# A two-layer hybrid decoder: the steps of the opening of layer 0 in another order

**Profiler page.** The page is one execution under the profiler, slowest core; times in us unless marked ns, Lnnn a source line. Parts: engine busy times, 40 slices in busy tenths (PEclk is TensorE's granted clock), DMA queues, the critical chain, the costliest instruction groups (busy, mean ns, idle before and its releaser), DMA issues.

```text
span 1057.5 us, 19369 instructions; the slowest of 8 cores (1045.0 to 1057.5 us)
## 1 busy us (share of the span) xinstructions
PE 806.1 (76%) x6808; PEld 396.1 (37%) x6900; DVE 669.4 (63%) x1362; ACT 464.8 (44%) x736; POOL 116.5 (11%) x165
## 2 busy tenths in 40 slices
PE   1277876766877887968999785786788878777994
PEld 0033533443433443323445442444434444222441
DVE  1264587857789765544583576874788874744475
ACT  2351341452545566754224134344355456656232
POOL 1010000006320010101000000002522000100000
PEclk9779987997998999989999897797899889988998
DMA  9985173200001174899988353320000044796164
GB/s 212 236 146 140 61 159 41 41 4 8 2 1 21 46 169 64 142 237 194 259 217 204 110 84 97 41 40 5 8 1 17 6 121 140 95 222 195 51 239 161
DMA packets 85822, 112.09 MB, mean 106 GB/s; under 512 B 10144, under 2 KB 55392, under 8 KB 84704
## 3 DMA queue, kind: packets, MB, share of 16 engines
q1 hardware_dynamic: 55472, 72.67, 24.0%
q0 software_dynamic: 30256, 38.18, 22.7%
HBM read 105.32 MB, written 26.91 MB: 125 GB/s over the span
## 4 chain that ended last, share of the span: by engine, by line
PE 54%; DVE 16%; issue 12%; ACT 10%; DMA 4%; SPq 3%; DVEq 1%; ACTq 0%; POOLq 0%
PE ps L709 25%; PE ps L1087 10%; PE ps L715 4%; DVE s_F L1577 3%; SPq L2331 3%; DVE s_wch L1577 3%; PE ps L737 2%; DMA s_F<-xT 2%; PE ps L835 1%; ACT L1251 1%; DVE s_F L1585 1%; PE ps L892 1%; DMA s_F<-c_rope 1%; ACT s_F L1256 1%; DMA s_mix<-cv 1%
## 5 line engine op out<-in xcount | busy, mean ns | idle before, releaser
L709 PE MATMUL ps<-s_hnT,s_wch 128*128 128x512 bf16 x1468 | 388.9, 417 | 49.1 <-ACT s_qb L1256 17.3
L709 PEld LDWEIGHTS ps<-s_hnT,s_wch 128*128 128x128 bf16 x1536 | 152.5, 105 | 248.7 <-issue 116.8
L1251 ACT ACT_TABLE_LOAD x83 | 106.5, 1283 | 2.5 <-PEq L351 1.1
L1087 PE MATMUL ps<-s_mix,s_wch 128*128 128x512 bf16 x372 | 95.0, 384 | 5.1 <-DVE s_mixs L1577 4.3
L1577 DVE TENSOR_TENSOR s_F<-ps,s_F 128x512 f32<-128x512 f32 x80 | 51.3, 686 | 53.5 <-PE ps L709 22.6
L715 PE MATMUL ps<-s_wch,s_hnT 128*128 128x260 bf16 (+1 forms) x512 | 67.6, 285 | 13.2 <-DVE s_F L1577 7.2
L715 PEld LDWEIGHTS ps<-s_wch,s_hnT 128*128 128x128 bf16 x512 | 49.6, 102 | 25.6 <-issue 15.5
L1577 DVE TENSOR_TENSOR s_ET<-ps,s_kf 128x512 bf16<-128x512 f32 x64 | 41.2, 685 | 25.3 <-PE ps L835 24.0
L1087 PEld LDWEIGHTS ps<-s_mix,s_wch 128*128 128x128 bf16 x384 | 37.5, 99 | 49.3 <-issue 6.2
L1256 ACT ACTIVATE s_kT<-ps 128x1024 bf16<-128x1024 bf16 (+1 forms) x22 | 19.8, 899 | 70.2 <-PE ps L844 52.8
L2214 POOL DMA_DIRECT2D s_wch<-w_in x14 | 12.5, 895 | 317.0 <-PE ps L835 137.4
(11 more groups left out here) (330 smaller groups left out, 1291.5 us busy)
## 6 DMA issues: line engine op xcount, KB each, us to landing
s_wch<-w_in POOLq DMA_DIRECT2D x12, 1024.0 KB, 12.3
s_F<-c_rope SPq DMA_DIRECT2D x8, 1024.0 KB, 7.1
s_hnT<-xT SPq DMA_DIRECT2D x2, 2048.0 KB, 14.4
s_xb<-xT SPq DMA_DIRECT2D x2, 2048.0 KB, 24.1
s_F<-xT SPq DMA_DIRECT2D x2, 2048.0 KB, 19.2
s_mix<-xT SPq DMA_DIRECT2D x2, 2048.0 KB, 12.9
s_xb<-ck POOLq DMA_DIRECT2D x8, 512.0 KB, 6.0
s_F<-cv POOLq DMA_DIRECT2D x8, 512.0 KB, 23.0
```

Source lines behind the costliest of these rows:

```text
L709: ins = e.matmul(ps[:, :], lhsT=wb[:, kt, c0:c0 + 128], rhs=hnT[:, kt, ts(b)], start=(kt == 0), stop=(kt == 7))
L1087: ins = e.matmul(ps[:, :], lhsT=wo[:, kt, cc(dt_ % 4)], rhs=mixt(kt, b), start=(kt == 0), stop=(kt == 7))
L1251: e.preload_act_table_set(home)
```

**Timings so far.**

| what | value |
|---|---|
| time, median of 2 runs | 1053.32 us (1052.79 to 1053.84) |
| the profiled execution | 1059.1 us, span 1057.5 us on the slowest core |
| spans of the 8 cores | 1045.0 to 1057.5 us |
| mean granted TensorE clock | 0.894 to 0.915 of full speed |
| busy, share of the span | TensorE 76%, VectorE 63%, ScalarE 44%, GpSimd 11% |
| chain that ended last | TensorE 54%, VectorE 16%, issue 12%, ScalarE 10%, DMA 4% |

**Computes.**

```python
for l in range(DEPTH):                                   # 2 layers, d_model 1024
    hn = rms_norm(x, norm_w[l])
    r_q, r_k, r_v, r_g, m_q, ..., m_f, s_u, s_g, a_q, a_g = split(hn @ w_in[l])
    ro, ret_new = retention(rope(r_q), rope(r_k) / 8, r_v, state)       # 4 heads, chunks of 128
    mh, c, n, m = mlstm(m_q, m_k / 8, m_v, m_i + b_i, log_sigmoid(m_f + b_f), c0, n0, m0)
    sy, s5r, s5i = s5(s_u, ...)                          # 16 groups, diagonal complex scan
    xa = mem_attend(a_q, mem @ w_mem_k[l], mem @ w_mem_v[l])
    mix = concat([head_norm(ro) * silu(r_g), head_norm(mh * sigmoid(m_o)) * silu(m_g),
                  glu(gelu(sy)) * silu(s_g), xa * silu(a_g)])
    x = x + mix @ w_out[l]
y = rms_norm(x, final_norm_w)
```

**Modification.** In layer 0, only block 0 is normalised before its projections, and block 1 after them; then the steps of unit 0 begin. The norms of blocks 2 and 3, the S5 inputs of all blocks, the samples' norm and S5 input, and some constants are placed between steps of units 0 and 1. The retention of the samples, which was spread over units 0 to 3, is spread over units 2 and 3. Block 2 of x is loaded for its norm into two weight slots, and block 3 into the place of block 1; the rope tables and w_v are loaded earlier, the weights come in the order A, B, F (before: F, B, A), and the memory weights are loaded once block 2 is normalised. Layer 1 keeps its order.

```diff
+OPEN_RS = [("rs", 0), ("rs", 1), ("memkv",), ("rs", 2), ("s5c", 2), ("rs", 3), ("s5c", 3), ("rs", 4), ("s5c", 4), ("rs", 5), ("rs", 6), ("rs", 7)] + [("s5c", i) for i in range(5, 9)]
+
+
+def opening(units):
+
+    p = projections(0, 0)
+    yield "norm_a", 0, 0
+    yield "norm_b", 0, 0
+    yield from p[:2]
+    yield "prep", 0
+    yield from p[6:]
+    yield from p[2:6]
+    yield "norm_a", 0, 1
+    yield "norm_b", 0, 1
+    first = {5: [("norm_a", 0, 2)], 7: [("s5d", 0)], 8: [("norm_b", 0, 2)], 10: [("s5c", 0, 0)], 13: [("s5_in", 0, 0)], 14: [("s5t", 0)]}
+    second = {2: [("s5_in", 0, 1)], 5: [("norm_a", 0, 3)], 8: [("norm_b", 0, 3)], 11: [("norm_s", 0), ("s5c", 0, 1)], 12: [("consts", 0)], 13: [("s5_in_s", 0)],
+              15: [("s5_in", 0, 2)], 17: [("s5_in", 0, 3)]}
+    for unit, side in zip(units[:2], (first, second)):
+        for k, st in enumerate(unit):
+            yield st
+            yield from side.get(k, [])
+
+
 def plan():
 
-    for b in range(NBLK):
-        yield "norm_a", 0, b
-        if b == NBLK - 1:
-            yield "norm_s", 0
-            yield "prep", 0
-        yield "norm_b", 0, b
-        if b > 0:
-            yield "s5_in", 0, b - 1
     for l in range(DEPTH):
 
         def of(side):
             return [(st[0], l) + st[1:] for st in side]
 
-        yield "s5_in_s", l
-        yield from projections(l, 0)[2:]
-        yield "s5_in", l, NBLK - 1
-        yield from projections(l, 0)[:2]
         units = [period(l, u) for u in range(2 * NBLK + 1)]
-        yield from weave(sum(units[:NBLK], []), of(RS))
+        if l == 0:
+            yield from opening(units)
+            yield from weave(sum(units[2:NBLK], []), of(OPEN_RS))
+        else:
+            yield "s5_in_s", l
+            yield from projections(l, 0)[2:]
+            yield "s5_in", l, NBLK - 1
+            yield from projections(l, 0)[:2]
+            yield from weave(sum(units[:NBLK], []), of(RS))
...
+    def xnorm(l, b, k0, n=1):
+        if (l, b) == (0, 2):
+            return wch[1 + k0 // 4][:].rearrange("p a b -> p (a b)").bitcast(F32)[:, 0:2048].rearrange("p (k t) -> p k t", k=4)[:, k0 % 4:k0 % 4 + n]
+        return (xb[1] if (l, b) == (0, 3) else xb[b])[:, k0:k0 + n]
+
+    def rope(l, b):
+        return mrowf(2, 2).rearrange("p (a t) -> p a t", a=4) if (l, b) == (0, 1) else Fall[:, 0:4, :]
...
+            if l == 0 and qk == 0:
+                e.wait_ge(*S.hn.at(0, b, 1))
...
+                if b == 2:
+                    e.wait_ge(*S.hn.at(0, 0, 1))
             for j in range(4):
+                if (l, b, j) == (0, 2, 2):
+                    e.wait_ge(*S.ld_x2h.at(0))
                 if l > 0:
                     e.wait_ge(*R.empty(("op", l - 1, b, 2 * j + 1 if b < 2 or l == DEPTH else 7)))
-                e.activation(out=squares(l, b)[:, 2 * j:2 * j + 2, :], in_=xb[b][:, 2 * j:2 * j + 2, :], func=AF.Square).then_inc(*S.sq.up(l, b, j))
+                e.activation(out=squares(l, b)[:, 2 * j:2 * j + 2, :], in_=xnorm(l, b, 2 * j, 2), func=AF.Square).then_inc(*S.sq.up(l, b, j))
...
+            if l == 0 and b > 0:
+                e.wait_ge(*S.hn.at(0, b - 1, 1))
+            elif b > 1:
                 e.wait_ge(*S.hn.at(l, b - 2, 1))
-            evac(key, rsb(b), bk(key)[:, :], AF.Ln, scale=1.0 / 1024, bias=EPS)
+            evac(key, rsb(l, b), bk(key)[:, :], AF.Ln, scale=1.0 / 1024, bias=EPS)
...
-            wload("F", l, W[:, 2816:3328])
             if l == 0:
+                wload("A", l, W[:, 0:512])
...
                 e.wait_ge(*S.ld_x[1].at(0))
-            wload("A", l, W[:, 0:512])
+                wload("F", l, W[:, 2816:3328])
+            else:
+                wload("F", l, W[:, 2816:3328])
+                wload("A", l, W[:, 0:512])
...
-                e.wait_ge(*S.ld_x[3].at(0))
+                e.wait_ge(*S.hn.at(0, 2, 1))
             wload("mem", l, d_wmk[l])
             wload("mem", l, d_wmv[l], 256)
...
+        rope_load(0, 0)
+        wv_load(0)
         e.dma_start(out=xb[1], in_=xTv[:, :, ts(1)]).then_inc(*S.ld_x[1].up(0))
+        rope_load(0, 1)
         for j, (dst, src) in enumerate(loads):
             e.dma_start(out=dst, in_=src).then_inc(*S.ld_const.up(j))
-        e.dma_start(out=xb[2], in_=xTv[:, :, ts(2)]).then_inc(*S.ld_x[2].up(0))
-        wv_load(0)
-        e.dma_start(out=xb[3], in_=xTv[:, :, ts(3)]).then_inc(*S.ld_x[3].up(0))
+        e.dma_start(out=xnorm(0, 2, 0, 4), in_=xTv[:, 0:4, ts(2)]).then_inc(*S.ld_x[2].up(0))
+        e.dma_start(out=xnorm(0, 2, 4, 4), in_=xTv[:, 4:8, ts(2)]).then_inc(*S.ld_x2h.up(0))
+        s5_load(0)
+        e.wait_ge(*S.hn.at(0, 1, 1))
+        e.dma_start(out=xb[1], in_=xTv[:, :, ts(3)]).then_inc(*S.ld_x[3].up(0))
+        for b in range(2, NBLK):
+            e.wait_ge(*S.roped.at(0, 2 * (b - 2), 1))
+            rope_load(0, b)
         for l in range(DEPTH):
-            e.wait_ge(*S.hn.at(l, 2, 1))
             if l > 0:
+                e.wait_ge(*S.hn.at(l, 2, 1))
                 e.wait_ge(*S.o_x[2].at(0))
                 e.wait_ge(*R.full(("op", l - 1, NBLK - 1, 7)))
-            e.dma_start(out=Fall[:, 0:4, :], in_=d_rope[:, :, ts(0)]).then_inc(*S.ld_rope.up(l, 0))
+                rope_load(l, 0)
+            else:
+                e.wait_ge(*S.hn.at(0, 3, 1))
+                e.dma_start(out=Sst, in_=d_sret[l]).then_inc(*S.ld_st.up(l, 0))
```

More of the change, by code:

```diff
@@ L526, in build @@
         wv = sig("dve_wv", DEPTH)
-        ld_rope = sig("ld_rope", DEPTH, NBLK, step=16)
+        ld_rope = sig("ld_rope", DEPTH * NBLK - 1, step=16)
+        ld_rope1 = sig("ld_rope1", 1, step=16)
+        ld_x2h = sig("ld_x2h", 1, step=16)
         roped = sig("dve_roped", DEPTH, NBLK, 2)
@@ L594, in build, with rope_sig @@
     G = Steps(sem("pool_step"))
+    def rope_sig(l, b):
+        n = l * NBLK + b
+        return (S.ld_rope1, 0) if n == 1 else (S.ld_rope, n - (n > 1))
     def kv_here(l, c):
@@ L618, in memT, with rsb @@
         return AP(wbuf("memT", l), 0, [[8 * SW, 128], [256, 8], [1, 256]])
-    def rsb(b):
-        return rs2[:] if b % 2 == 0 else kTf[:].bitcast(F32)
+    def rsb(l, b):
+        return rs2[:] if l == 0 or b % 2 == 0 else kTf[:].bitcast(F32)
+    def xnorm(l, b, k0, n=1):
[4 more added lines that the diff above has]
+        return mrowf(2, 2).rearrange("p (a t) -> p a t", a=4) if (l, b) == (0, 1) else Fall[:, 0:4, :]
     def squares(l, b):
@@ L625, in squares @@
             return hnT[:, :, ts(b % 2)]
-        return (hnT if b < 2 else mix)[:, :, ts(b)]
+        return (hnT if b < 2 or l == 0 else mix)[:, :, ts(b)]
     def xa_qg(b):
@@ L639, in mrowf @@
         return mrow(i, n).bitcast(F32)
-    u1 = [t.rearrange("p a b -> p (a b)") for t in (obuf2[:].rearrange("p a b c -> p (a b) c"), ET[:])]
+    u1 = [[mrow(6), mrow(7)], [t.rearrange("p a b -> p (a b)") for t in (obuf2[:].rearrange("p a b c -> p (a b) c"), ET[:])]]
     x0f = xb0[:].rearrange("p a b -> p (a b)")
@@ L652, in build @@
     WVK = [(0, 4), (4, 2), (6, 2)]
+    wvp = [[mrowf(6, 2)[:, 256 * k0:256 * (k0 + nk)] for k0, nk in WVK], wvp]
     xp_s, xo_s = (t[:].bitcast(F32) for t in sq2)
@@ L732, in norm_b @@
         def norm_b(l, b):
+            if l == 0 and b > 1:
+                R.rotate([DB])
             ps = take(("nrm", l, b), "A")
@@ L1105, in s5_in_s @@
         def s5_in_s(l):
-            R.rotate(range(6))
+            R.rotate(range(6) if l > 0 else PB)
             e.wait_ge(*S.hns.at(l))
@@ L1271, in norm_b @@
             key = ("nrm", l, b)
-            if b > 1:
+            if l == 0 and b > 0:
+                e.wait_ge(*S.hn.at(0, b - 1, 1))
+            elif b > 1:
                 e.wait_ge(*S.hn.at(l, b - 2, 1))
-            evac(key, rsb(b), bk(key)[:, :], AF.Ln, scale=1.0 / 1024, bias=EPS)
+            evac(key, rsb(l, b), bk(key)[:, :], AF.Ln, scale=1.0 / 1024, bias=EPS)
             e.wait_ge(*R.empty(key))
-            e.activation(out=rsb(b), in_=rsb(b), func=AF.Exp, scale=-0.5).then_inc(*S.rs.up(l, b))
+            e.activation(out=rsb(l, b), in_=rsb(l, b), func=AF.Exp, scale=-0.5).then_inc(*S.rs.up(l, b))
         def norm_s(l):
@@ L1290, in memkv @@
         def memkv(l):
-            e.wait_ge(*S.o_u[0].at(l))
+            if l > 0:
+                e.wait_ge(*S.o_u[0].at(l))
             for mt in range(2):
@@ L1407, in rs @@
             if i == 0:
-                e.wait_ge(*S.hn.at(l, 1, 1))
+                e.wait_ge(*S.hn.at(l, 3 if l == 0 else 1, 1))
                 if l > 0:
@@ L1509, in s5_in @@
                 key = ("su", l, b, ft)
-                evac(key, u1[ft].rearrange("p (s j) -> p s j", s=8)[:, :, b * 64:(b + 1) * 64], bk(key)[:, :].rearrange("p (j s) -> p s j", s=8))
+                evac(key, u1[l][ft].rearrange("p (s j) -> p s j", s=8)[:, :, b * 64:(b + 1) * 64], bk(key)[:, :].rearrange("p (j s) -> p s j", s=8))
         def s5d(l):
             table(AF.Exp)
+            if l == 0:
+                e.wait_ge(*S.ld_const.at(8))
```

(64 more changed lines are left out.)

**Estimate beforehand.** Up to 90 us the kernel was taken as bound by loads and step order, not TensorE. A 45 us gain less 23 us given back (11, 8 and 4) left 22 us, so 1031 us, range 1010 to 1050.

**Effect.** The edit cost 1.4% of the run time.

The changed kernel takes 1070.61 us (median of 12 runs) against 1055.01 us for the kernel before on the same chips (10 runs): 1.0139 times as long, with a 95% interval of 1.0105 to 1.0172. It is slower, by about 15 us, which is clear of the noise but less than 2%. Runs in which the cores of one die were disturbed are in the medians but not in the ratios.

The account below looks back on a forecast made before the run.

Parts of the forecast that it names:

- Unit 0 starts near 45 us: Opening: block 1 of x lands near 38 to 42 us, so unit 0 starts near 45 us instead of 90, gaining 45 us.
- the 10.32 us from 79.55 us on: End of the opening in the kernel before: read as the q/k projections of block 0, taking 10.32 us.
- Room for about half: Units 0 and 1: idle TensorE and VectorE time takes about half of the moved work; 11 us charged.
- The 8 us of waiting for block 2 of x: Early unit 0: block 2 lands near 64 us, its squares on ScalarE stand early, costing 8 us of waiting.
- about 4 us more: Units 2 and 3: the samples' retention, packed there, costs about 4 us more.
- a way to the other side: Unit 0 waits for block 2's squares until after 70 us, units 2 and 3 choke on VectorE; nothing won, 1056 us.

**Why the prediction was wrong.**

I forecast 1031 us and the kernel took 1070.6. The sum had a gain of 45 us, from unit 0 beginning at 45 us instead of 90, and 23 us given back: 11 for the work moved between the steps of units 0 and 1, 8 for a wait for block 2 of x, 4 for the samples' retention packed into units 2 and 3. As measured, at the first score matmuls of each unit, the gain was 39.4 us, units 0 and 1 gave back 40.3 and units 2 and 3 another 10.9.

**The main cause.** The steps that the change put between the steps of units 0 and 1 cost some 12 us more there than as a block ahead of them. With the interleaving alone undone (the side steps in one block ahead of unit 0 again), and all loads, buffers and the packing of units 2 and 3 kept, the kernel took 1058.2 us, 1.0011 times the kernel before on the same chips; with it, 1070.6 us, 1.0139 times. Unit 2 began at 150.5 us in the first and at 162.7 us in the second, unit 4 at 242.5 and 256.3.

**"Unit 0 starts near 45 us."** It starts at 56.8 us (96.2 before by the same mark, the first score matmuls, so the gain was 39.4 us and not 45). I counted only megabytes to block 1 of x. That landing I had about right: the transfer that GpSimd issues behind it went out at 42.9 us. (The transfers that I summed to 9 MB are 7.9 MB by their sizes in the trace, and others ran among them.) But weights A land at 31.0 us, then the rotation of q and k (34.5 to 42.6 us) and the preparation of v's weights (42.9 to 48.4) follow one another on VectorE, and the squares of block 1 begin at 53.8 us, behind four copies of v on ScalarE. From 31.0 us on the chain of the engines set the start, not the bytes. I also misread a row of the kernel before: the 10.32 us from 79.55 us on are not the q and k projections alone. They begin with the gates and the last S5 input, whose second half is read out at 86.5 us, and q is first read at 88.3:

```profile
86.50 0.60 ACT L1256 ACTIVATE s_ET<-ps 128x512 bf16<-128x512 f32 x1 [1.13 <-PE ps L709]
...
88.31 1.29 DVE L1577 TENSOR_TENSOR s_F<-ps,s_F 128x512 f32<-128x512 f32 x2 [8.39 <-PE ps L709]
```

**"Room for about half" of the moved work.** This is the step that failed, and it turned the sign: that half of the moved work would fit into idle time of units 0 and 1. I charged 11 us for moved work and 8 for a wait for block 2 of x; units 0 and 1 grew from 65.6 to 105.9 us, by 40.3. I had read room off TensorE's idle share, 30 of 120 us in the stretches where those units stood. That idle time is made of waits of a chain that passes from engine to engine, and a step put in one engine's order ahead of the chain's next step lengthens the chain instead of filling its gaps. Direct evidence: 8.0 us of norm taken off VectorE brought unit 2 10.6 us forward, and moving the second halves of the norms (and the samples' norm and input) behind the state updates that were ready, with no work taken away, brought it 8.5 us forward. A granted clock of 0.80 in units 0 and 1, against 0.94 with the steps ahead of them, goes with a little of it: up to unit 2 TensorE was busy 93.27 us against 90.67.

**The work was cheaper where it stood.** Ahead of unit 0 part of it ran while x landed. Leaving out the same 56 matmuls of the S5 inputs, about 11 us of TensorE's busy time, brought unit 0 4.8 us forward in the kernel before, and unit 2 9.3 us forward in the changed one. Against the same kernel with the steps ahead, the interleaving removed 16.0 us of TensorE's idle time ahead of unit 0 and made 23.0 us of new idle time in units 0 and 1. The prediction had no term for this: it took the idle time of the opening as won by the earlier start.

**The 8 us of waiting for block 2 of x.** They did not come. The landing was forecast well, near 64 us: its two halves were issued at 45.5 and 46.8 us and took about 16.7 us. But its squares, which I had put early in unit 0, begin at 79.2 us with no wait. That the 8 us were charged at all hid part of the error in the term before, by luck.

**The retention of the samples packed into units 2 and 3, "about 4 us more".** Those units grew from 82.7 to 93.6 us, by 10.9. But most of that is a shift: with the steps ahead, units 0 and 1 shrank from 65.6 to 53.9 us, as the samples' retention had left them, units 2 and 3 took 92.0, and unit 4 began 2.0 us earlier than before. Packing is not the loss up to there. Nor are the mLSTM weights, issued 50 us later than before: with the projections of the memory tokens placed in unit 1 TensorE's 6.6 us wait for them vanished, waits for VectorE of 5.1 and 3.9 us came in its place, and the time was 1.0146 times that of the kernel before. With the steps ahead they were issued 39 us later than before, and the time was that of the kernel before.

The prediction also named a way to the other side, at 1056 us: nothing is won by the early start, as ScalarE waits for block 2 of x until after 70 us and units 2 and 3 then choke on VectorE. Its form was near, no gain from the early start, but the agents were the wrong ones.

The Trainium skill, "Perfetto Trace Analysis", section "Optimization Strategy", says that where the most contended engine changes over time, interleaving the regimes may help. No run here shows it helping: a regime bound by loads and one bound by a chain were interleaved, and the time rose by 1.4%; moving the second halves of the norms four to eight steps later gave back more than half of that, by the ratio (1.0054, interval 1.0002 to 1.0106, against 1.0139).

What stays open: how the rest of the 12 us splits. The changed kernel's wait of 5.8 us for the rotated q and k of block 2 behind the S5 tables on ScalarE, and its 7.1 us for the norm of block 1, were read in the trace and not tried by themselves. Both are as long with the second halves of the norms moved back, and neither is there with the steps ahead of unit 0, so they are candidates for the rest. Open too are some 4 us behind unit 4: the first unit of layer 1 begins 16.0 us later than in the kernel before where unit 4 began 11.8 us later, and with the steps ahead 2.2 us later where unit 4 began 2.0 us earlier. The interleaving is not what makes them.

**What to carry to other kernels.**

Idle shares of two engines in a stretch are not room for more steps when the stretch is a chain that passes between in-order engines: ask for each step to be put in what stands right behind it on each engine, and whether that is ready. Before work is moved out of a load-bound opening, see how much of it is free there: the idle time that the work filled is no gain of an earlier start. If steps must go between others, put them behind what the next engine waits for.

**What was not expected of the hardware.**

With 56 matmuls of the S5 inputs left out of layer 0 of the kernel before, unit 2 began 4.4 us earlier, yet the whole took 1040.4 us against 1058.7. Unit 4 began at 235.7 us against 244.5, so as much again arises in units 2 and 3, whose instructions are the same. The first unit of layer 1 began 9.7 us earlier (567.8 against 577.5), and the rest arises behind that. The profiled execution had a granted clock of 0.901 to 0.924 on its cores, the kernel before 0.894 to 0.915. The S5 values differ there too; none of this was taken apart.
